# Sample projection in strips, reordered state transposes, unread products in waits, and one-hot row products for the first expert

### Which function is being tuned?

```python
D_MODEL, SEQ, DEC_BATCH, N_EXPERTS, D_EXPERT, TOP_K = 1024, 512, 8, 16, 256, 2

# end of layer 0's mixer: 512 attention channels and 256 convolution channels into 1024
y = jnp.concatenate([attn, conv], axis=-1) @ w_out
...
def moe_ffn(h, router_w, router_bias, w1, w3, w2):
    tok = h.reshape(n * t, d)
    scores = jax.nn.softmax(jnp.dot(tok, router_w), axis=-1)
    sel = scores + router_bias
    ...                                    # best group of four, then its best two experts: eidx
    gate = jnp.take_along_axis(scores, eidx, axis=-1)
    gate = gate / gate.sum(-1, keepdims=True)
    combine = (jax.nn.one_hot(eidx, N_EXPERTS) * gate[..., None]).sum(1)
    a = jnp.einsum('md,edf->mef', tok, w1)
    b = jnp.einsum('md,edf->mef', tok, w3)
    g = jax.nn.silu(a) * b * combine[..., None]
    return jnp.einsum('mef,efd->md', g, w2)
```

### What was edited?

- `warm` issues products of the identity with constants into a bank that nobody reads: three at the end of the attention stage, four in the merge stage after the state is copied, and ten ahead of the router's tables in each layer.
- In the merge stage the transposes of the convolution state come after the second spread of merge weights, into another bank, and VectorE's first merge comes ahead of the copy of the state.
- The sample tile's projection holds its 8 columns in a tile of 32 (zero-padded), puts the six slices of the contraction side by side in four 32-row strips of a bank, copies the strips to SBUF, and adds them by a product with a 0/1 constant.
- The rows of expert 0 are no longer gathered and transposed in the expert stage. VectorE makes a one-hot of token to slot, and TensorE forms the transposed rows at the end of the router by products of `k.h` with it: 4 of the 8 column blocks ahead of the tables, 4 behind them. The gathers begin with pass 1, and the order in which the row buffers are cleared and filled is moved by one.

```diff
+def warm(k, pe, b, n):
+    for _ in range(n):
+        pe.matmul(bank(k, b), cst(k, "ident"), k.cst[:, 0:512], start=True, stop=True)
 def cst(k, name, rows=P):
...
                 pe.transpose(bank(k, g)[0:NH, t * P:(t + 1) * P], k.merge[:, g, t], ident)
+        warm(k, pe, 3, 3)
...
         self.flag = sb("flags", [P, 2, NE])
+        self.first, self.own_rank = sb("first_expert_rows", [P, NT, P]), sb("first_expert_rank", [P, 3, NT])
+        self.picked = k.sem(f"route{l}_picked")
         (self.w_in, self.turned, self.kept, self.lg, self.shifted, self.exped, self.chosen,
...
+        warm(k, pe, 0, 10)
         pe.wait_ge(self.chosen, 1)
...
+        def first_rows(half):
+            for kk in range(4 * half, 4 * half + 4):
+                for t in range(NT):
+                    R = rows_of(t)
+                    pe.matmul(bank(k, half)[:, (kk % 4) * P:(kk % 4 + 1) * P], k.h[0:R, t, kk * P:(kk + 1) * P],
+                              self.first[0:R, t], start=t == 0, stop=t == NT - 1)
+        pe.wait_ge(self.picked, 1)
+        first_rows(0)
         pe.wait_ge(self.slots, 1)
...
                           self.valr[:, n, 0:2].rearrange("p r e -> p (r e)"), start=n == 0, stop=n == 2 * NT - 1)
+        first_rows(1)
...
             L(dve.tensor_reduce(self.rank[:, 0, j], self.tmp[:], AX, ALU.add))
+        L(dve.scalar_tensor_tensor(out=self.own_rank[:, 0:2], in0=self.rank[:, 0], scalar=1.0, in1=self.oh[:, :, :, 0],
+                                   op0=ALU.add, op1=ALU.mult))
+        L(dve.scalar_tensor_tensor(out=self.own_rank[:, 2], in0=self.own_rank[:, 0], scalar=-1.0, in1=self.own_rank[:, 1],
+                                   op0=ALU.add, op1=ALU.add))
+        tt(self.first[:], cst(k, "slot").unsqueeze(1).to_broadcast([P, NT, P]),
+           self.own_rank[:, 2].unsqueeze(2).to_broadcast([P, NT, P]), ALU.is_equal).then_inc(self.picked, 1)
         dve.tensor_copy(k.counts[:], bank(k, 6)[:, NT * NE:(NT + 1) * NE])
...
     place = ORDER.index
-    mixT = sb("mixT", [P, 6, TOK])
+    mixT = sb("mixT", [P, 6, SEQ])
+    mixTs = sb("mixT_samples", [P, 6, 32])
+    part = sb("sample_strips", [P, 2, 512])
+    strips_done, part_kept = sem("sample_strips_done"), sem("sample_strips_kept")
     turned_rows = sb("merge_or_turned_rows", [P, KT * TOK])
...
         last.then_inc(g_turned, 1)
-        pe.wait_ge(st_in, 32)
-        for cc in range(2):
-            for i in range(2):
-                last = pe.transpose(bank(k, 3)[:, cc * 256 + i * 120:cc * 256 + (i + 1) * 120],
-                                    strow[:, i, cc * P:(cc + 1) * P], ident[0:120, 0:120])
-        last.then_inc(st_turned, 1)
+        def turn_state():
+            pe.wait_ge(st_in, 32)
+            for cc in range(2):
+                for i in range(2):
+                    last = pe.transpose(bank(k, 7)[:, cc * 256 + i * 120:cc * 256 + (i + 1) * 120],
+                                        strow[:, i, cc * P:(cc + 1) * P], ident[0:120, 0:120])
+            last.then_inc(st_turned, 1)
...
             half, j = i // NPAIR, i % NPAIR
-            if i == 1:
-                pe.wait_ge(st_kept, 1)
             if i >= 2:
...
             pe.wait_ge(c_backk, max(q, 1) + 1)
+            if t == PT:
+                for hh in range(2):
+                    for kk in range(6):
+                        j = 32 * (kk % 4)
+                        last = pe.matmul(bank(k, 2 + hh)[j:j + 32], mixTs[:, kk], k.wo[kk // 4][:, kk % 4, 512 * hh:512 * hh + 512],
+                                         start=kk < 4, stop=kk >= 4 or kk in (2, 3))
+                last.then_inc(strips_done, 1)
+                return
             for hh in halves:
...
+        def sum_strips():
+            pe.wait_ge(part_kept, 1)
+            for hh in range(2):
+                last = pe.matmul(bank(k, 2 + hh)[0:NS], cst(k, "strips")[:, 0:NS], part[:, hh], start=True, stop=True)
+            last.then_inc(mixed, 1)
         def turn(t):
...
         spread(1)
+        turn_state()
+        pe.wait_ge(st_kept, 1)
+        warm(k, pe, 7, 4)
         pe.wait_ge(st_kept, 2)
...
         turn(1)
+        sum_strips()
         project(3)
...
             src = back_bank(t).rearrange("p (c n) -> p c n", c=2)[:, :, 0:R]
-            act.copy(mixT[:, 4:6, t * P:t * P + R], src).then_inc(c_backk, 1)
+            if t == PT:
+                act.wait_ge(cleared, 3)
+            act.copy(mixT[:, 4:6, t * P:t * P + R] if t < PT else mixTs[:, 4:6, 0:NS], src).then_inc(c_backk, 1)
...
         keep_turned(0)
+        act.wait_ge(strips_done, 1)
+        act.copy(part[:].rearrange("p a n -> p (a n)"), bank(k, 2, 2)).then_inc(part_kept, 1)
         keep_back(3)
...
         dve.tensor_scalar(small[:, 1:2], small[:, 0:1], -SCALE, None, ALU.mult).then_inc(sp_neg, 1)
+        merge(0)
         dve.wait_ge(st_turned, 1)
-        dve.tensor_copy(stT[:], bank(k, 3).rearrange("p (c m) -> p c m", c=2)[:, :, 0:240]
+        dve.tensor_copy(stT[:], bank(k, 7).rearrange("p (c m) -> p c m", c=2)[:, :, 0:240]
                         .rearrange("p c (n w) -> p c n w", n=NS)).then_inc(st_kept, 1)
-        merge(0)
         dve.wait_ge(st_kept, 1)
...
         norm.normalise(dve, ch, 1, 1)
+        dve.wait_ge(cleared, 3)
         dve.wait_ge(o_rowT, 1)
-        dve.tensor_copy(mixT[:, 0:4, SEQ:TOK], bank(k, 7)[:, 0:NPAIR * NS].rearrange("p (j n) -> p j n", n=NS)).then_inc(o_rowT_kept, 1)
+        dve.tensor_copy(mixTs[:, 0:4, 0:NS], bank(k, 7)[:, 0:NPAIR * NS].rearrange("p (j n) -> p j n", n=NS)).then_inc(o_rowT_kept, 1)
         for t in ORDER[2:]:
...
         pool.memset(cs[:], 1.0).then_inc(cleared, 1)
+        pool.memset(mixTs[:], 0.0).then_inc(cleared, 1)
         pool.wait_ge(c_var, 1)
...
     XS = NPASS % NW
+    CLEARED = (1, 2, 3, 0)
     plan = Plan(k, st, l)
...
     def _(sp):
-        for i in range(fixed):
+        for i in range(1, fixed):
             sp.wait_ge(got[i], 16)
...
-        pe.wait_ge(got[0], 16)
-        turn_x(0, P).then_inc(x_turned, 1)
         for j, (w, R, _) in enumerate(passes):
...
             if j + 1 < NPASS:
-                pe.wait_ge(got[(j + 1) % NW], 16 * ((j + 1) // NW + 1))
+                pe.wait_ge(got[(j + 1) % NW], 16 * ((j + 1 + NW - 1) // NW))
                 turn_x((j + 1) % NW, passes[j + 1][1]).then_inc(x_turned, 1)
...
-        for i in range(NW):
+        keep_x(P).then_inc(x_kept, 1)
+        for i in CLEARED:
             act.mul(XG[:, i], k.cst[:, 0:D], 0.0).then_inc(cleared, 1)
-        act.wait_ge(x_turned, 1)
-        keep_x(P).then_inc(x_kept, 1)
         for j, (w, R, _) in enumerate(passes):
...
             if j + 1 < NPASS:
-                act.wait_ge(x_turned, j + 2)
+                act.wait_ge(x_turned, j + 1)
                 keep_x(passes[j + 1][1]).then_inc(x_kept, 1)
...
         ch.n = k.dve_n
+        keep_x(P).then_inc(x_kept, 1)
         ch.link(plan.experts(dve, ch))
...
         plan.rows(dve, ch).then_inc(planned, 1)
-        dve.wait_ge(x_turned, 1)
-        keep_x(P).then_inc(x_kept, 1)
         for j, (w, R, _) in enumerate(passes):
...
             if j + 1 < NPASS:
-                dve.wait_ge(x_turned, j + 2)
+                dve.wait_ge(x_turned, j + 1)
                 keep_x(passes[j + 1][1]).then_inc(x_kept, 1)
...
                 pool.wait_ge(planned, 1)
-            if j >= NW:
-                pool.wait_ge(x_turned, j - NW + 1)
+            if j > NW:
+                pool.wait_ge(x_turned, j - NW)
             else:
-                pool.wait_ge(cleared, j + 1)
+                pool.wait_ge(cleared, CLEARED.index(j % NW) + 1)
             gather(j % NW, passes[j][1], get(j), got[j % NW])
-        for j in range(min(fixed, NW)):
-            fetch(j)
-        for j in range(min(fixed, NW), NW):
+        for j in range(1, NW):
             fetch(j)
...
                 pool.wait_ge(further_ready, 1)
-                pool.wait_ge(x_turned, j + 1)
+                pool.wait_ge(x_turned, j)
                 gather(XS, P, k.get[l][:, NPASS:NPASS + 1], e_got)
...
             scatter(j % NW, R, k.put[l][:, col:col + 1], put[j % NW])
```

### What does the profiler show before the change?

The page is one execution under the profiler, slowest core; times in us unless marked ns, Lnnn a source line. Parts: engine busy times, 40 slices in busy tenths (PEclk is TensorE's granted clock), DMA queues, the critical chain, the costliest instruction groups (busy, mean ns, idle before and its releaser), DMA issues. The chain is left out here.

```text
span 1045.9 us, 10611 instructions
## 1 busy us (share of the span) xinstructions
PE 911.8 (87%) x3755; PEld 526.2 (50%) x3755; DVE 395.2 (38%) x985; ACT 189.4 (18%) x475; POOL 210.4 (20%) x269
## 2 busy tenths in 40 slices
PE   5999999999899987999729998995696399999976
PEld 4744456666567664534524454442575244544432
DVE  0023344433532145565361411113994514211127
ACT  2200111321321143101120122111231211111110
POOL 0024234432242220001010122111220101222111
PEclk8999999999999997599759999998796599999998
DMA  8072589376367765241418799997454296999934
GB/s 294 16 255 78 204 301 349 105 274 237 136 206 266 257 245 180 91 141 41 142 34 301 263 332 366 345 347 256 166 167 159 61 319 222 357 361 346 325 134 176
DMA packets 120004, 231.53 MB, mean 221 GB/s; under 512 B 12905, under 2 KB 80033, under 8 KB 119167
## 3 DMA queue, kind: packets, MB, share of 16 engines
q1 hardware_dynamic: 109742, 208.82, 58.6%
q0 software_dynamic: 10208, 22.02, 5.9%
HBM read 217.45 MB, written 64.06 MB: 269 GB/s over the span
## 5 line engine op out<-in xcount | busy, mean ns | idle before, releaser
L432 PE MATMUL banks<-expert_w_a,xT 128*128 128x512 f32 x576 | 257.7, 601 | 1.6 <-ACT glu_gate L606 1.2
L432 PEld LDWEIGHTS banks<-expert_w_a,xT 128*128 128x128 f32 x576 | 152.4, 270 | 88.6 <-issue 45.1
L1895 POOL DMA_INDIRECT results<-moe_results,result_rows x34 | 34.7, 1019 | 284.4 <-DVE moe_results L1831 177.6
L1695 PE MATMUL banks<-expert_w_a,moe_rowsT 128*128 128x512 f32 x160 | 80.1, 658 | 10.7 <-issue 8.6
L1819 DVE TENSOR_TENSOR moe_gated<-moe_silu,banks 128x256 f32<-128x256 f32 (+1 forms) x34 | 12.5, 366 | 197.3 <-ACT moe_silu L1770 155.8
L652 DVE TENSOR_TENSOR qk_rows<-banks,b_in_chunk 128x512 f32<-128x512 f32 x24 | 16.6, 690 | 159.3 <-PE banks L432 106.7
L1695 PE MATMUL banks<-expert_w_b,moe_rowsT 128*128 128x512 f32 x160 | 72.3, 606 | 0.5 <-DVE moe_rowsT L1815 0.5
L1695 PEld LDWEIGHTS banks<-expert_w_a,moe_rowsT 128*128 128x128 f32 x160 | 32.9, 212 | 53.9 <-issue 50.4
L579 ACT ACTIVATE probs<-scores,neg_max 128x128 f32<-128x128 f32 (+1 forms) x96 | 39.8, 416 | 106.1 <-DVE neg_max L670 105.5
L1245 PE MATMUL banks<-expert_w_a,mixT 128*128 128x512 f32 (+1 forms) x120 | 54.7, 612 | 0.6 <-ACT mixT L1329 0.6
L791 POOL TENSOR_TENSOR rope_parts<-qk_rows,constants 128x128 f32<-128x128 f32 x24 | 17.4, 723 | 183.6 <-DVE qk_rows L652 183.6
(11 more groups left out here) (343 smaller groups left out, 1241.1 us busy)
## 6 DMA issues: line engine op xcount, KB each, us to landing
expert_w_a<-in_moe_w SPq DMA_DIRECT2D x48, 1024.0 KB, 12.0
expert_w_b<-in_moe_w SPq DMA_DIRECT2D x48, 1024.0 KB, 12.2
expert_w_a<-in_w_in SPq DMA_DIRECT2D x10, 2048.0 KB, 8.5
out_s_attn<-in_cache_attn_w SPq DMA_DIRECT2D x8, 2044.0 KB, 15.8
expert_w_b<-results SPq DMA_DIRECT2D x12, 512.0 KB, 5.4
sample_key_query<-in_cache_attn_w SPq DMA_DIRECT2D x16, 256.0 KB, 9.2
sample_key_query<-sample_q SPq DMA_DIRECT2D x16, 256.0 KB, 10.0
expert_w_a<-in_cache_attn_w SPq DMA_DIRECT2D x16, 256.0 KB, 4.1
```

The costliest lines, as they stand in the source:

```text
L432: last = pe.matmul(bank(k, u % 2), tile_cols(kk, c // 3, t), W[:, (c + 1) % 2, kk], start=kk == 0, stop=kk == KT - 1)
L1695: last = pe.matmul(bank(k, 2 + b), XT[:, kk], w13(slot)[:, kk], start=kk == 0, stop=kk == KT - 1)
L1895: pool.indirect_dma_start(out=out, out_offset=bass.IndirectOffsetOnAxis(ap=rows, axis=0), in_=Y[:, slot, 0:n], in_offset=None, bounds_chec ...
```

### What were the times without the change?

| | |
|---|---|
| time, median of 3 runs (range) | 1045.92 us (1045.04 to 1049.95) |
| the profiled execution's own time | 1047.71 us |
| its span in the trace | 1045.9 us |
| mean granted TensorE clock | 0.914 |
| TensorE matmul busy | 911.8 us (87%) |
| TensorE weight load busy | 526.2 us (50%) |
| VectorE busy | 395.2 us (38%) |
| ScalarE busy | 189.4 us (18%) |
| GpSimd busy | 210.4 us (20%) |
| DMA | 231.53 MB, mean 221 GB/s |

### Faster or slower?

The edit cost 2.0% of the run time.

The changed kernel took 1067.65 us (median of 4 runs, 1067.3 to 1068.3) against 1045.78 us for the kernel before; the ratio is 1.0201, 95% interval 1.0182 to 1.0221. It is slower by about 22 us. The profiled execution took 1067.3 us, with a span of 1065.1 us.

What follows compares the result with a forecast made beforehand. The prediction took TensorE to bound the kernel where the change acts. From 1045.9 us it took 5 for the sample projection, 1.5 for the state's transposes and 5 for the first expert: about 1034.5 us, range 1027 to 1046.

Steps and rivals of the forecast that it cites:

- should be up before the row products: Behind each router: the clock, risen about 3.4 us into the up products before, would be up ahead of the row products.
- strongest way to the other side: Clock falls between unread and row products: these take 18 us, each layer loses some 7, kernel near 1054 us; slower 0.11.
- The price of a row product: Behind each router: 0.115 us per record at the full clock, so 9.2 us for 80 records, half ahead of the tables.
- The expected gain of the first expert's part: Router to first expert: gather wait and transposes go, one-hot and 80 records come; net about minus 2.5 us per layer.
- The up products at the full clock: First expert's pass: with the clock already up, the up products save about 1.9 of their 8.77 us.
- The sample projection: Merge stage: strips take about 3.5 us and summing products 1.75 instead of 10.47, ScalarE's copy hidden; minus 5 us.
- The merge stage's front: Moved state transposes remove a 2.91 us wait; unread products cost about 2.5 and perhaps 1, higher clock helps; minus 1.5 us.

### Why was the prediction wrong?

The forecast was 1034.5 us, a gain of 11 us; measured were 1067.65 us, a loss of 22 us (ratio 1.0201, 1.0182 to 1.0221).

The main cause of the measured loss is TensorE's clock in the row products, the 40 products (80 records) per layer that form the first expert's transposed rows. Ahead of them stand the ten unread products and three small products that rank the tokens of each expert (rank products). Between the rank products and the row products TensorE waits 2.5 us for VectorE's one-hot; 1.2 us into the row products the granted clock falls from 1.00 to 0.50, and the 80 records take 21.0 us in each layer. With three unread products put into that gap, the clock stayed at 1.00, the 80 records took 12.2 us, and the kernel took 1046.2 us instead of 1067.65. Of those 21.4 us, 17.7 are the row products themselves (8.9 and 8.8 us in the two layers), about 0.7 per layer are the products of the slot table, which stand between the two groups of row products (1.77 to 1.10 us from their start to the second group), and where the rest lies stays open. With the same three products ahead of the rank products, the gap left open, it took 1069.4 us. With the first expert's rows gathered as before, and without the ten unread products, it took 1043.4 us.

**The step that failed** is that the clock, brought up by the ten unread products, "should be up before the row products" and serve them and the products behind them. It was up, as forecast: it stood at 1.00 at the end of the unread products. What the step left out is that it has to stay up across a gap of 2.5 us in which TensorE does next to nothing. The forecast did name this fall as its strongest way to the other side, with 1054 us, but gave the slower side a chance of 0.11; it also priced the fall too low, with 18 us for the 80 records where they took 21.0. The gap could be estimated beforehand: in the trace of the kernel before, VectorE's work on the ranks ends 1.2 us after the last rank product (815.30 to 816.46 us), and the forecast itself put the one-hot at 1.2 us. The Trainium skill, page "TensorE: Matmul & The Clock Gate", section "HAM oscillation — how this bites in real kernels", warns that idle gaps between bursts of products throttle TensorE again and that the price is paid at each one. This trace agrees on both, with 21.0 us instead of 12.2 for the same records in each layer; but its gap, of 2.48 us, is shorter than those that the section tells of, and there the measurement decides.

**The price of a row product was mis-sized.** The forecast took 0.115 us per record from the router's logits, whose products move 16 columns; the row products move 128 and took 0.152 us at the full clock (6.08 us for 40) and 0.275 at the half clock (10.98 for 40). So the 80 records cost 12.2 us, not 9.2, even with the clock up.

**The expected gain of the first expert's part was therefore not there at any clock.** From the router's last logits to the up products (the first products of the first expert's pass) it took 32.0 and 32.4 us before, 42.6 and 42.7 us with the change, and 32.2 and 33.1 us with the gap filled. The waits for the gather (7.5 and 7.9 us) and for the slot table's one-hot (5.0 us) were gone, but 80 records, the gap ahead of them and a wait of 1.8 us for VectorE's copy behind them had taken their place: from the rank products to the up products it was 18.6 and 18.9 us before, and 18.8 and 18.4 us with the gap filled. With the gap filled, the ten unread products held the rank products back only in layer 1, by 1.3 us; in the changed kernel it was 1.4 us in each layer, where the forecast had about 1. The forecast of 2.5 us gained per layer became 10.5 us lost with the change, and none gained with the clock held.

**The up products at the full clock**, 1.9 us each, did not come: they took 9.03 and 9.06 us, since the clock was still down. With the gap filled they took 8.83 and 8.57 us, because the clock fell once more about where they begin (a mean of 0.68 in the window from 544 to 548 us). With the gap filled and an unread product behind each column block of row products as well, the up products took 7.13 us, but the kernel 1059.4.

**The sample projection was right in its place.** In strips it took 3.63 us instead of 10.47, with 1.88 us for the two summing products and ScalarE's copy hidden, and the stretch around it got 4.84 us shorter; the forecast said 5. Its 3.5 us for the strips came close, but not from the row that it named: 16 records in 1.92 us give 2.9 us for 24, so the agreement is partly luck. Put alone into the kernel before, the strips gave 1043.7 us against 1045.5 us, a ratio of 0.9982 (0.9964 to 1.0001); the interval includes no difference, so a gain in the whole time is not shown. The Trainium skill, page "TensorEngine Tiling (Array Packing)", section "Theoretical Speedup", gives up to four times where a dimension is at most 32. Here it was 2.9 times, for six slices in four strips.

**The merge stage's front was wrong in sign.** The wait of 2.91 us for the state went away, but the three unread products at the end of the attention stage let TensorE begin the merge stage 2.1 us later (at 406.77 instead of 404.68 us), and the four behind the state's transposes took 6.77 us at a clock that had fallen by then (0.50 from about 411.6 to 421.9 us), where the forecast had perhaps 1. The first projection began 2.5 us later than before, where a gain of 1.5 was forecast; the forecast's own terms, 2.9 us gained and 3.5 spent, gave a gain only through a higher clock, for which it had no row. TensorE's first products of the stage and the start of the first projection, before and with the change:

```profile
404.68 0.38 PE L1160 MATMUL banks<-constants,sample_scores 128*64 128x128 f32 x2 [1.65 <-PEq L2313]
...
436.41 7.24 PE L1245 MATMUL banks<-expert_w_a,mixT 128*128 128x512 f32 x12
...
406.77 0.38 PE L1190 MATMUL banks<-constants,sample_scores 128*64 128x128 f32 x2 [1.06 <-PEq L2361]
...
438.92 7.10 PE L1282 MATMUL banks<-expert_w_a,mixT 128*128 128x512 f32 x12
```

### What carries over to other kernels?

Unread products that bring TensorE's clock up are lost if it falls again in a gap behind them: look for the gap between them and the work that needs the clock, and try them there. Six records per layer in a gap of 2.5 us were worth 21 us here; the same six ahead of it, nothing. And before a transfer is replaced by products, price the product by a row with the same number of moving columns, at both clocks: here the products were no better than the gather even at the full one.

### What did the runs show of the hardware that was not expected?

A stream of row products without a break kept a clock that was up (1.00 for the 13 us from 529 to 542 us with the gap filled), yet did not bring it back in the changed kernel: it ran for 21 us at 0.50 from its fall to the end of the row products, and the clock rose only about 3.9 us into the up products. Without the ten unread products (1066.2 us) the clock rose inside the row products in layer 0, some 14 us after they began, and not in layer 1. The Trainium skill, page "TensorE: Matmul & The Clock Gate", section "Part 1: The HAM clock gate", says that the throttled state is the default and that activity releases it; in these rows 21 us of gapless products did not always release it, and what decides between the two outcomes stays open.

A wait of 1.83 us ahead of the up products of layer 0 had both outcomes too. With the gap filled, and row products as the last work ahead of the wait, the clock fell 1.2 us into the up products; with an unread product as the last work ahead of it, the clock stayed at 1.00 through the wait and the up products.

A record that moves 16 columns took 0.115 us and one that moves 128 took 0.152 us at the full clock: eight times the columns for 1.3 times the time.
